# Step sizes from fp32 products in four column strips, two raw units ahead of the mixer, and single waits taken apart, in a one-core hybrid encoder layer

## The chip, the cores and the metric

The kernel runs on one core of a Trainium2 chip. The metric is the device time of one execution in microseconds (us), lower is better. Matrix products run on TensorE (PE), elementwise work on VectorE (DVE) and ScalarE (ACT), masks, small copies and some transfers on GpSimd (POOL), and the weight transfers are issued by SyncE (SP). TensorE's clock has two levels, 1.2 and 2.4 GHz; the profile gives the granted clock as a share of the higher one.

## What is computed

One layer for 512 new frames of a prompt and 8 streams of 16 frames, 640 columns (tokens) in all, in fp32:

```python
x = x + 0.5 * swiglu_1(rmsnorm(x))                        # FFN 1
u = rmsnorm(x); P = u @ w_in                              # one projection, split:
lru_x, lru_gate, z, xbc, dt_raw, gate_logits = split(P, [1024, 1024, 2048, 3072, 32, 2048])
y_lru = gelu(lru_gate) * rglru(causal_conv(lru_x))        # sequence scan, branch A
dt = softplus(dt_raw + ssd_dt_bias)                       # step sizes: 32 columns of P
y = ssd_scan(silu(causal_conv(xbc)), dt, ...)             # branch B, 4 groups of 8 heads
y = group_rmsnorm(y * silu(z))
m = sigmoid(gA) * (y_lru @ w_br_lru) + sigmoid(gB) * (y @ w_br_ssd)
x = x + m @ w_out
x = x + 0.5 * swiglu_2(rmsnorm(x)); out = rmsnorm(x)      # FFN 2
```

The conv histories and scan states of the prompt and of the streams are outputs too.

## The kernel before

The residual lies in SBUF as `resid`, 8 tiles of 128 features by 640 tokens. A **unit** of PE is one output tile: 128 output columns of a weight, 8 weight tiles, each product made three times in a fast fp32 format with the operands split in a high and a low part (`w_hi` by `x_hi`, `w_lo` by `x_hi`, `w_hi` by `x_lo`), twice for the two halves of 320 tokens: 48 matmuls. `unit(u, o, ...)` waits that the weights of unit u are split (`w_lo_done`) and that its PSUM pair is free. There are two pairs, `pu[0]` and `pu[1]`, used in turn: output o takes the pair of output o-2, and `open_out(o)` waits on `out_free` until that one is read out. ACT copies a loaded weight to `w_hi` and DVE subtracts it to get `w_lo` (`cut_weights`), two units ahead of use; `take` waits for an output and cuts the weights of the unit after the next. All engines run in program order, each its own; they meet at semaphores alone.

**Head of the mixer** (the stage that most of the change is in). After FFN 1, `x_hi` and `x_lo` hold the raw residual times the norm's gains, and `act_hi` and `act_lo` are to hold the normalised tiles. The PE order is: a unit for the 32 step-size columns (`U_DT`, of whose 128 output rows 32 are used) on the raw tiles, the fp32 sum of squares (`norm_sum`), the first gate unit `U_GL` and the first recurrent unit `U_LRU` (the conv input of LRU tile 0), both on raw tiles and scaled behind (`scale_raw`), transposes of the step sizes, the unit `U_LRU + 1` (GELU gate of tile 0) on normalised tiles, 26 transposes that only keep PE busy (`keep_busy`, whose output nobody reads), and then the units of tile 1. `norm_rstd` on ACT (Ln, then Exp) and `norm_scale` on DVE (a Newton step) make the factor `rstd`. DVE then makes 8 normalised tiles (`norm_tile`, with `norm_rest` for the low part; ACT's `norm_cut` the high part), and only after these ACT spreads the first recurrent output into `ext` (`to_ext`), and the first step of DVE's `convolve` frees its PSUM pair. `lru_gates(0)`, four fp32 products for the gates of tile 0, stands inside the unit of tile 1 after its fourth weight tile (`first_gates`); what follows from it on ACT and DVE up to `g_t` frees the pair of `U_LRU + 1`.

**Four groups of the scan.** In the table `FILL` other units stand between the steps of the scan: z gates, branch A (`bl`) and B (`br`) outputs, gates `gl` (A) and `gs` (B). The one buffer `gbuf` serves the gates: a gate is computed, combined, written to DRAM (`gate_spill`), and the next use waits for that. `LAST_UNITS` (`gl` 6, `gl` 7, `gs` 7) come behind the fourth group, then the last branch units.

**Start and end.** 13 `keep_busy` transposes stand ahead of the input transposes. In FFN 2 `norm_sum` stands after the first unit. At the very end DVE adds the second half of the last output to the residual, then takes four small steps for the row factors of the first half (`token_scale(0)`).

## Time and profile before

| | us |
|---|---|
| median of 3 runs | 1850.54 (1849.28 to 1850.76) |
| the profiled execution | 1850.2 |
| its span (first to last instruction) | 1848.3 |
| PE busy | 1831.8 |
| DVE busy | 1101.1 |
| ACT busy | 661.1 |

The span and what lies around it (1.9 us) make the profiled execution's time. A matmul's recorded time includes filling and draining the array, so PE shows as busy while it is merely latent; the distance from one start to the next tells its rate. Idle time of an engine counts where another waits for it.

### The profile page before, as it was taken

The numbers are of one execution on the slowest core, as the hardware profiler recorded it, in microseconds if no ns is written. First come the engines' busy times: TensorE is split into PE (matmuls) and PEld (weight loads), VectorE is DVE, ScalarE is ACT, GpSimd is POOL, SyncE is SP. The second block draws the span as 40 slices with busy tenths as digits, with TensorE's granted clock in tenths as the row PEclk, the third lists the DMA queues.
The fourth block names the chain that finished last, engine by engine and source line by source line (L and its number), as shares of the span: only waits on it lengthen the run. The fifth ranks groups of instructions, "written<-read, shape, count | busy, mean of one in ns | idle before, by whom it ended". The sixth has DMA issues, their size and how long they took to land.

```text
span 1848.3 us, 31161 instructions
## 1 busy us (share of the span) xinstructions
PE 1831.8 (99%) x12578; PEld 1782.3 (96%) x12578; DVE 1101.1 (60%) x1354; ACT 661.1 (36%) x878; POOL 130.3 (7%) x258
## 2 busy tenths in 40 slices
PE   9999999999999999999999999999999999999998
PEld 8999999999999999989989989998999999999998
DVE  6443444245787875787787887877754433442444
ACT  5221332123577752344244245243342212221224
POOL 4000000000011220111001101000200000000000
PEclk9999999999999999999999999999999999999999
DMA  5222222222422243353344335336622222222222
GB/s 150 79 68 78 69 79 68 80 70 70 137 63 81 70 142 113 111 170 97 109 149 128 102 114 160 108 98 216 203 59 82 77 75 73 79 68 79 69 67 91
DMA packets 273103, 185.09 MB, mean 100 GB/s; under 512 B 7341, under 2 KB 260469, under 8 KB 272769
## 3 DMA queue, kind: packets, MB, share of 16 engines
q1 hardware_dynamic: 239984, 129.52, 24.5%
q0 software_dynamic: 10240, 35.86, 6.2%
q10 hardware_dynamic: 22800, 18.62, 3.1%
q8 instruction: 55, 0.90, 0.2%
q14 instruction: 24, 0.19, 0.0%
HBM read 161.43 MB, written 22.53 MB: 100 GB/s over the span
## 4 chain that ended last, share of the span: by engine, by line
PE 91%; DVE 4%; ACT 2%; DMA 1%; issue 1%; ACTq 0%; POOL 0%; DVEq 0%; POOLq 0%
PE pu L659 84%; PE pn L895 1%; DMA gbuf<-gate_spill 1%; PE pn L788 1%; PE pn L937 1%; PE pn L918 1%; PE pn L912 1%; DVE w_lo L1501 1%; PE pn L949 0%; PE pn L884 0%; PE pu L970 0%; ACT w_hi L1035 0%; DVE squares L1495 0%; DVE x_lo L1495 0%; DVE bc L1495 0%
## 5 line engine op out<-in xcount | busy, mean ns | idle before, releaser
L1501 DVE TENSOR_TENSOR w_lo<-w_raw,w_hi 128x1024 fp32r<-128x1024 f32 x240 | 294.0, 1225 | 465.1 <-ACT w_hi L1035 463.6
L659 PE MATMUL pu<-act_hi,w_hi 128*128 128x320 f32 x1940 | 452.4, 314 | 4.6 <-DVE gbuf L1859 1.6
L659 PE MATMUL pu<-act_lo,w_hi 128*128 128x320 f32 x1940 | 443.0, 309 | 0.1
L659 PE MATMUL pu<-act_hi,w_lo 128*128 128x320 f32 x1940 | 442.3, 309 | 0.0
L1035 ACT ACTIVATE w_hi<-w_raw 128x1024 fp32r<-128x1024 f32 x240 | 253.7, 1057 | 515.9 <-PE pu L659 509.0
L659 PEld LDWEIGHTS pu<-act_hi,w_hi 128*128 128x128 f32 x1940 | 323.8, 188 | 20.3 <-issue 17.1
L659 PE MATMUL pu<-x_hi,w_hi 128*128 128x320 f32 x1440 | 328.9, 310 | 1.2 <-DVE ff_g L1557 0.7
L659 PE MATMUL pu<-x_lo,w_hi 128*128 128x320 f32 x1440 | 328.1, 309 | 0.0
L659 PE MATMUL pu<-x_hi,w_lo 128*128 128x320 f32 x1440 | 328.1, 309 | 0.0
L659 PEld LDWEIGHTS pu<-act_lo,w_hi 128*128 128x128 f32 x1940 | 324.8, 188 | 1.2 <-DVE act_lo L1566 0.6
L659 PEld LDWEIGHTS pu<-act_hi,w_lo 128*128 128x128 f32 x1940 | 325.0, 188 | 0.0
L659 PEld LDWEIGHTS pu<-x_hi,w_hi 128*128 128x128 f32 x1440 | 240.7, 188 | 2.3 <-DVE ff_g L1557 1.2
L659 PEld LDWEIGHTS pu<-x_lo,w_hi 128*128 128x128 f32 x1440 | 240.7, 188 | 0.0
L659 PEld LDWEIGHTS pu<-x_hi,w_lo 128*128 128x128 f32 x1440 | 240.7, 188 | 0.0
L1342 ACT ACTIVATE lmat<-lmat 128x1024 f32<-128x1024 f32 x20 | 21.2, 1060 | 134.4 <-DVE lmat L1952 134.4
L1074 ACT ACTIVATE act_hi<-ff_h 128x640 f32 (+1 forms) x44 | 32.5, 739 | 94.3 <-DVE ff_h L1564 94.3
L1071 ACT ACTIVATE ff_t<-ff_g 128x640 f32<-128x640 f32 x44 | 32.5, 739 | 91.8 <-DVE ff_g L1557 91.8
L659 PE MATMUL pu<-yn_hi,w_hi 128*128 128x320 f32 x256 | 62.5, 325 | 1.3 <-DVE w_lo L1501 1.2
L1566 DVE TENSOR_TENSOR act_lo<-ff_h,act_hi 128x640 f32 (+1 forms) x44 | 36.3, 826 | 45.5 <-ACT act_hi L1074 45.5
L659 PE MATMUL pu<-yn_lo,w_hi 128*128 128x320 f32 x256 | 58.4, 309 | 0.0
L659 PE MATMUL pu<-yn_hi,w_lo 128*128 128x320 f32 x256 | 58.2, 309 | 0.0
L1495 DVE SCALAR_TENSOR_TENSOR ff_a<-ff_t,ff_g 128x640 f32<-128x640 f32 x44 | 36.3, 825 | 35.4 <-ACT ff_t L1071 35.4
(337 smaller groups left out, 1882.4 us busy)
## 6 DMA issues: line engine op xcount, KB each, us to landing
w_raw<-in_ffn_w_up_dram SPq DMA_DIRECT2D x87, 512.0 KB, 3.8
w_raw<-in_w_in_dram SPq DMA_DIRECT2D x73, 512.0 KB, 3.9
w_raw<-in_ffn_w_down_dram SPq DMA_DIRECT2D x32, 512.0 KB, 3.9
da_rep<-e_spill POOLq DMA_DIRECT2D x20, 512.0 KB, 4.2
w_raw<-in_w_br_ssd_dram SPq DMA_DIRECT2D x16, 512.0 KB, 3.6
w_raw<-in_ffn_w_down_dram SPq DMA_DIRECT2D x16, 384.0 KB, 3.4
gate_spill<-gbuf ACTq DMA_DIRECT2D x18, 320.0 KB, 2.6
merged<-gate_spill POOLq DMA_DIRECT2D x8, 640.0 KB, 5.7
```

Of the source, the lines that this page charges most:

```text
L659: ins = pe.matmul(dst[:, h, :], w[:, side, c, :], a[:, k, h * HALF:(h + 1) * HALF], start=(at == 0), stop=(at == n - 1))
L788: ins = pe.matmul(pn[w][:, h, 0:HALF], w_gates[:, w, :], xc[:, h * HALF:(h + 1) * HALF], start=True, stop=True)
L895: ins = pe.matmul(pn[0][r:r + HD, 0, (h // 2) * P:(h // 2 + 1) * P], xd[:, h, :], lmat[:, h, :], start=True, stop=True)
L912: ins = pe.matmul(pn[0][:, 1, q * P:(q + 1) * P], ht[:, 2 * q:2 * q + 2, :].rearrange("n a b -> n (a b)"), xft(g, 5)[:, t * P:(t + 1) * P] ...
L918: pe.matmul(pn[1][:, 1, :], b_tok[:, :], xdd[:, :, :].rearrange("p h d -> p (h d)"), start=True, stop=True).then_inc(s["ssd_p"], 1)
L1035: act.activation(w_hi[:, side, :, :], w_raw[:, side, :, :], ACT.Copy).then_inc(s["w_hi_done"], 1)
L1071: act.activation(ff_t[:, :], ff_g[:, :], ACT.Tanh, scale=0.5).then_inc(s["ff_th"], 1)
L1074: act.activation(feature_tile(mid_hi, i), ff_h[:, :], ACT.Copy).then_inc(s["ff_hi"], 1)
L1342: act.activation(lmat[:, :, :], lmat[:, :, :], ACT.Exp).then_inc(s["ssd_a"], 1)
L1495: return dve.scalar_tensor_tensor(out=dst, in0=a, scalar=scalar, in1=b, op0=op0, op1=op1)
L1501: dve.tensor_tensor(w_lo[:, side, :, :], w_raw[:, side, :, :], w_hi[:, side, :, :].bitcast(F32), ALU.subtract).then_inc(s["w_lo_done"], 1)
L1566: dve.tensor_tensor(feature_tile(mid_lo, i), ff_h[:, :], feature_tile(mid_hi, i).bitcast(F32), ALU.subtract).then_inc(s["ff_lo"], 1)
```

## The change

1. The unit for the step sizes goes. In its place, 16 fp32 matmuls (`dt_unit`) multiply the 32 weight columns, scaled by the gains on POOL once during FFN 1, with `resid` itself: weight tile 4c + j writes PSUM rows 32j to 32j + 31, so four column strips of the array hold four partial sums. DVE scales all 128 rows; five fp32 products with four stacked identities (`dt_sum`) add the strips and transpose.
2. Both units of LRU tile 0 run on raw tiles. `norm_sum` moves into the gate unit, behind its seventh weight tile. The first unit on normalised tiles is that of LRU tile 1, with 4 filler transposes behind each of five of its weight tiles; `lru_gates(0)` stands after this unit. The 26 fillers and those at the start go.
3. `gs` gates: ACT's tanh frees the PSUM pair, not DVE's add behind it. `gl` 7 gets a buffer of its own, loaded early. In the last units DVE's work on `gl` 6 and `gl` 7 moves ahead. The first branch output of a scan step moves ahead of the four `xf` steps. The wait for the transfer of `hp_rows` moves one instruction back.
4. FFN: the first product with `rstd` goes ahead of a weight split, and in FFN 2 `norm_sum` moves behind the sixth weight tile of the first unit. At the end `token_scale(0)` goes ahead of the residual's second half.

```diff
@@ PE
-                            unit(uu, ou, 2, 2, 0, x_hi, x_lo, ready=cut)
-                        between()
+                            unit(uu, ou, 2, 2, 0, x_hi, x_lo, ready=cut, amid={5: between})
...
-            keep_busy(5)
             pe.wait_ge(s["g1_in"], 16)
             pe.transpose(pn[1][:, 0, 0:KT], g1_rows[:, :], ident[0:KT, 0:KT]).then_inc(s["g1_mm"], 1)
-            keep_busy(8)
...
-            unit(U_DT, O_DT, 1, 1, 0, x_hi, x_lo, ready=("xh_done", "xl_done", XH_RAW, 0))
-            norm_sum(SQ_MIX + KT)
-            unit(U_GL, O_GL, 1, 1, 0, x_hi, x_lo)
+            def dt_unit():
+
+                pe.wait_ge(s["dt_g"], 1)
+                for c in range(KT // 4):
+                    for h in range(2):
+                        for j in range(4):
+                            ins = pe.matmul(pn[1][HEADS * j:HEADS * (j + 1), h, 0:HALF], dt_weight[:, 4 * c + j, :],
+                                            resid[:, 4 * c + j, h * HALF:(h + 1) * HALF], start=(c == 0), stop=(c == KT // 4 - 1))
+                            if c == KT // 4 - 1 and h == 1:
+                                ins.then_inc(s["dt_mm"], 1)
+
+            unit(U_GL, O_GL, 1, 1, 0, x_hi, x_lo, ready=("xh_done", "xl_done", XH_RAW, 0),
+                 amid={6: lambda: norm_sum(SQ_MIX + KT)})
+            dt_unit()
             unit(U_LRU, O_LRU, 2, 2, 0, x_hi, x_lo)
-            pe.wait_ge(s["out_free"], O_DT + 1)
+            unit(U_LRU + 1, O_LRU + 1, 2, 2, 0, x_hi, x_lo)
+            pe.wait_ge(s["const"], N_CONST + 3)
+            pe.wait_ge(s["dt_rows"], 1)
             for t in range(NT):
-                ins = pe.transpose(pn[1][:, 0, t * HEADS:(t + 1) * HEADS], dt_raw[:, t * P:(t + 1) * P], ident[0:HEADS, 0:HEADS])
+                ins = pe.matmul(pn[1][:, 0, t * HEADS:(t + 1) * HEADS], dt_raw[:, t * P:(t + 1) * P], dt_sum[:, :], start=True, stop=True)
             ins.then_inc(s["dt_p"], 1)
-            unit(U_LRU + 1, O_LRU + 1, 2, 2, 0, act_hi, act_lo, ready=("xh_done", "xl_done", XH_MIX, 0),
-                 amid={4: lambda: keep_busy(5), 5: lambda: keep_busy(5)})
-            keep_busy(16)
...
-            unit(U_LRU, O_LRU, 2, 2, 1, act_hi, act_lo, amid={3: first_gates})
+            unit(U_LRU, O_LRU, 2, 2, 1, act_hi, act_lo, ready=("xh_done", "xl_done", XH_MIX, 0),
+                 amid={k: lambda: keep_busy(4) for k in range(2, 7)})
+            pe.wait_ge(s["dt_v"], 1)
+            lru_gates(0)
@@ ACT
-            norm_rstd(1, 1.0 / D_MODEL, between=lambda: take(U_DT, O_DT, 1, 1, 0))
+            norm_rstd(1, 1.0 / D_MODEL, between=lambda: take(U_GL, O_GL, 1, 1, 0))
...
+                act.wait_ge(s["out_free"], O_AT["gs", m])
                 act.activation(halves(gbuf[:, :]), out(O_AT["gs", m]), ACT.Tanh, scale=0.5,
-                               bias=v(V_BG + KT + m)).then_inc(s["gs_th"], 1)
+                               bias=v(V_BG + KT + m)).then_inc(s["out_free"], 1)
                 cut_behind(("gs", m))
-                freed(("gs", m))
+                act.wait_ge(s["gs_add"], m + 1)
@@ DVE
-                    def up_pair(i):
-                        take(uu, ou, 2, 2, i)
+                    def up_pair(i, first=False):
+                        take(uu, ou, 2, 2, i, not first)
                         dve.tensor_tensor(halves(ff_g[:, :]), halves(rstd[:, :]), out(ou), ALU.mult).then_inc(s["out_free"], 1)
+                        if first:
+                            cut_weights(uu + 2, 2, i)
...
                             else:
+                                token_scale(0)
                                 dve.wait_ge(s["out_ready"], O_FIN)
                                 stt(r, out(O_FIN - 1)[:, h, :], 0.25, r, ALU.mult, ALU.add).then_inc(s["out_free"], 1)
-                                token_scale(0)
...
-                    outputs(t)
-                    fill(behind[t][:-1])
                     held = behind[t][-1:]
-                    for name in held:
-                        begin(name)
+                    if t == NT - 2:
+                        outputs(t, lambda: begin(held[0]))
...
-            norm_scale(GROUPS + 1, 0.25 / 512)
+            norm_scale(GROUPS + 1, 0.25 / 512, amid=lambda: fill(LAST_UNITS[:1]))
             dve.wait_ge(s["rs_step"], 4 * (GROUPS + 1) + 4)
-            fill(LAST_UNITS[:1])
```

The change shows in the order at three places. **ACT, from the end of FFN 1 to the first conv input of the recurrent branch** (`w_hi` is the copy in `cut_weights`, `rtmp` the Ln, `act_hi` a `norm_cut`, `ext` the spreading of `U_LRU`'s output). Before:

```order
L1035 ACTIVATE w_hi<-w_raw 128x1024 [waits w_in0,out_ready]
L1056 ACTIVATE rtmp<-pn,eps_col 128x640 [waits sq_summed,ln_ready]
L1059 ACT_TABLE_LOAD
L1059 ACTIVATE rstd<-rtmp 128x640 [waits rs_act]
L1063 ACTIVATE act_hi<-squares 128x640 [waits xn_done] x2
L1035 ACTIVATE w_hi<-w_raw 128x1024 [waits w_in1,out_ready]
L1063 ACTIVATE act_hi<-squares 128x640 [waits xn_done]
L1165 ACTIVATE gbuf<-pu,vec 128x640 [waits raw_v]
L1063 ACTIVATE act_hi<-squares 128x640 [waits xn_done] x5
L1035 ACTIVATE w_hi<-w_raw 128x1024 [waits w_in0,out_ready]
L1174 ACTIVATE ext<-pu 128x40x16 [waits hist_in,raw_v]
```

And now:

```order
L1049 ACTIVATE w_hi<-w_raw 128x1024 [waits w_in0,out_ready]
L1070 ACTIVATE rtmp<-pn,eps_col 128x640 [waits sq_summed,ln_ready]
L1073 ACT_TABLE_LOAD
L1073 ACTIVATE rstd<-rtmp 128x640 [waits rs_act]
L1175 ACTIVATE gbuf<-pu,vec 128x640 [waits raw_v]
L1077 ACTIVATE act_hi<-squares 128x640 [waits xn_done] x2
L1049 ACTIVATE w_hi<-w_raw 128x1024 [waits w_in1,out_ready]
L1077 ACTIVATE act_hi<-squares 128x640 [waits xn_done] x6
L1187 ACTIVATE ext<-pu 128x40x16 [waits hist_in,raw_v]
```

The Ln still stands behind a weight copy that waits for the output of a unit; that unit was `U_DT` and is `U_GL` now, which holds `norm_sum` within it. `ext` stands behind all eight `act_hi`, as before.

**PE, the entry of the first unit of LRU tile 1.** Before, behind the last weight tile of `U_LRU + 1` of tile 0 and the last fillers:

```order
L659 MATMUL pu<-act_hi,w_hi 128x320 [waits xh_done]
L659 MATMUL pu<-act_hi,w_hi 128x320
L659 MATMUL pu<-act_hi,w_lo 128x320 x2
L659 MATMUL pu<-act_lo,w_hi 128x320 [waits xl_done]
L659 MATMUL pu<-act_lo,w_hi 128x320
L765 MATMUL pn<-ident 128x128 x16
L659 MATMUL pu<-act_hi,w_hi 128x320 [waits out_free,w_lo_done]
L659 MATMUL pu<-act_hi,w_hi 128x320
L659 MATMUL pu<-act_hi,w_lo 128x320 x2
```

Now, behind the raw unit `U_LRU + 1` of tile 0 and the five products with `dt_sum`:

```order
L668 MATMUL pu<-x_hi,w_lo 128x320 x2
L668 MATMUL pu<-x_lo,w_hi 128x320 x2
L823 MATMUL pn<-dt_sum,dt_raw 128x32 [waits dt_rows,const]
L823 MATMUL pn<-dt_sum,dt_raw 128x32 x4
L668 MATMUL pu<-act_hi,w_hi 128x320 [waits xh_done,out_free,w_lo_done]
L668 MATMUL pu<-act_hi,w_hi 128x320
L668 MATMUL pu<-act_hi,w_lo 128x320 x2
L668 MATMUL pu<-act_lo,w_hi 128x320 [waits xl_done]
L668 MATMUL pu<-act_lo,w_hi 128x320
```

The unit waits for `out_free` in both; what stood between (a unit on normalised tiles, 26 fillers) has moved ahead on raw tiles or gone.

**PE, the gates of tile 0** (`pn<-xc,w_gates`). Before, four weight tiles into the unit:

```order
L659 MATMUL pu<-act_lo,w_hi 128x320 x2
L659 MATMUL pu<-act_hi,w_hi 128x320 x2
L659 MATMUL pu<-act_hi,w_lo 128x320 x2
L659 MATMUL pu<-act_lo,w_hi 128x320 x2
L788 MATMUL pn<-xc,w_gates 128x320 [waits conv,wg_in,dt_v]
L788 MATMUL pn<-xc,w_gates 128x320 x3
L659 MATMUL pu<-act_hi,w_hi 128x320 x2
L659 MATMUL pu<-act_hi,w_lo 128x320 x2
```

Now:

```order
L668 MATMUL pu<-act_lo,w_hi 128x320
L773 MATMUL pn<-ident 128x128 x4
L668 MATMUL pu<-act_hi,w_hi 128x320 [waits xh_done]
L668 MATMUL pu<-act_hi,w_hi 128x320
L668 MATMUL pu<-act_hi,w_lo 128x320 x2
L668 MATMUL pu<-act_lo,w_hi 128x320 [waits xl_done]
L668 MATMUL pu<-act_lo,w_hi 128x320
L794 MATMUL pn<-xc,w_gates 128x320 [waits conv,wg_in,dt_v]
L794 MATMUL pn<-xc,w_gates 128x320 x3
L668 MATMUL pu<-act_hi,w_hi 128x320 [waits out_free,w_lo_done]
L668 MATMUL pu<-act_hi,w_hi 128x320
```

They have moved behind the whole unit and its last fillers, directly ahead of the unit `U_LRU + 1` of tile 1, which waits for `out_free`.

## Rows read from the trace of the kernel before

**Rows 1.** The page: busy time (share of the span) and instructions of each engine.

```profile
PE 1831.8 (99%) x12578; PEld 1782.3 (96%) x12578; DVE 1101.1 (60%) x1354; ACT 661.1 (36%) x878; POOL 130.3 (7%) x258
```

**Rows 2.** What PE waited for: us in total, times, longest us.

```profile
PE pu L659 <- DVE w_lo L1501: 2.4, 3, 1.2
...
PE pu L659 <- DVE gbuf L1859: 1.6, 3, 0.5
PE pu L659 <- DVE gbuf L1495: 0.8, 2, 0.6
PE pu L659 <- DVE ff_g L1557: 0.7, 1, 0.7
...
PE pu L659 <- DVE squares L1888: 0.5, 1, 0.5
PE pu L659 <- DVE acc_ssd L1882: 0.4, 1, 0.4
```

**Rows 3.** Timeline of PE, mixer head: start, us, engine, line, what, xcount, [idle before <-releaser].

```profile
482.19 0.46 PE L659 MATMUL pu<-x_hi,w_hi 128*128 128x320 f32 x2
...
489.23 1.24 PE L676 MATMUL pn<-rvar,ones 128*128 128x320 f32 x4
...
490.60 0.46 PE L659 MATMUL pu<-x_hi,w_lo 128*128 128x320 f32 x2
...
509.49 0.71 PE L765 MATMUL pn<-ident 128*128 128x128 f32 x5
509.95 0.54 PE L659 MATMUL pu<-act_hi,w_hi 128*128 128x320 f32 x2
...
513.69 1.91 PE L765 MATMUL pn<-ident 128*128 128x128 f32 x16
...
516.03 0.53 PE L659 MATMUL pu<-act_hi,w_hi 128*128 128x320 f32 x2 [0.43 <-DVE xc L1495]
...
519.63 2.31 PE L788 MATMUL pn<-xc,w_gates 128*128 128x320 f32 x8
...
525.67 0.53 PE L659 MATMUL pu<-act_hi,w_hi 128*128 128x320 f32 x2 [0.20 <-DVE g_t L1495]
```

**Rows 4.** Timeline of ACT, end of the unit `U_DT`.

```profile
489.42 1.06 ACT L1035 ACTIVATE w_hi<-w_raw 128x1024 fp32r<-128x1024 f32 x1 [0.80 <-PE pu L659]
490.56 0.80 ACT L1056 ACTIVATE rtmp<-pn,eps_col 128x640 f32<-128x640 f32 x1
```

**Rows 5.** Timeline of DVE, from `rstd` to the first conv step.

```profile
495.16 0.82 DVE L1495 SCALAR_TENSOR_TENSOR rstd<-rtmp,rstd 128x640 f32<-128x640 f32 x1
...
513.79 1.23 DVE L1501 TENSOR_TENSOR w_lo<-w_raw,w_hi 128x1024 fp32r<-128x1024 f32 x1 [0.55 <-ACT w_hi L1035]
515.00 2.73 DVE L1495 SCALAR_TENSOR_TENSOR xc<-ext,vec,xc 128x640 f32<-128x640 f32 x3
```

**Rows 6.** Timeline of PE: eight fp32 products in four column strips.

```profile
949.67 1.07 PE L949 MATMUL pn<-h_t,c_half 128*32 128x256 f32 x16
```

**Rows 7.** Timeline of PE: first fillers and input transposes.

```profile
1.99 1.33 PE L765 MATMUL pn<-ident 128*128 128x128 f32 x5 [1.99 <-POOL ones L453]
...
5.64 1.70 PE L776 MATMUL pu<-ident,x_rows 128*128 128x128 f32 x7
```

**Rows 8.** Busy time by stretch, end of the span: us, PE busy, PEclk, DMA share, GB/s.

```profile
1842.50:1844.80 2.30, 0.00 (x0) 1.00 1.00 406
1844.80:1848.30 3.50, 0.00 (x0) 0.51 0.73 287
```

**Rows 9.** Timeline of PE: entries of `gs` 7 and of the last branch units.

```profile
1274.45 0.56 PE L659 MATMUL pu<-act_hi,w_hi 128*128 128x320 f32 x2 [0.64 <-DVE w_lo L1501]
...
1282.98 0.56 PE L659 MATMUL pu<-yn_hi,w_hi 128*128 128x320 f32 x2 [1.22 <-DVE w_lo L1501]
```

**Rows 10.** Timeline of DVE: the four small steps of `token_scale(0)`.

```profile
1837.64 0.16 DVE L1622 RECIPROCAL fin<-fin 128x2 f32<-128x2 f32 x1
...
1838.03 0.36 DVE L1495 SCALAR_TENSOR_TENSOR fin<-fin 128x2 f32<-128x2 f32 x2
```

More of the change, by code:

```diff
@@ L45 @@
 U_FFN1, O_FFN1 = 0, PRE_OUTS
-U_DT, O_DT = U_FFN1 + FFN_UNITS, O_FFN1 + FFN_UNITS
-U_GL, O_GL = U_DT + 1, O_DT + 1
+U_GL, O_GL = U_FFN1 + FFN_UNITS, O_FFN1 + FFN_UNITS
 U_LRU, O_LRU = U_GL + 1, O_GL + 1
@@ L221, in layer @@
         eps_col = sb(ctx, "eps_col", [P, 1])
+        dt_sum = sb(ctx, "dt_sum", [P, HEADS])
         ln_col = sb(ctx, "ln_col", [P, 1])
@@ L377, in _ @@
             load_ffn(*FFNS[0], True)
-            load(0, U_DT, 1, 0, cols(W_IN, COL_DT))
             load(0, U_GL, 1, 0, cols(W_IN, COL_MIX))
@@ L1157, in _ @@
             ffn(U_FFN1, O_FFN1, 0, 0, act_hi, False)
-            norm_rstd(1, 1.0 / D_MODEL, between=lambda: take(U_DT, O_DT, 1, 1, 0))
+            norm_rstd(1, 1.0 / D_MODEL, between=lambda: take(U_GL, O_GL, 1, 1, 0))
+            act.wait_ge(s["raw_v"], 1)
+            act.activation(halves(gl_buf[0]), out(O_GL), ACT.Tanh, scale=0.5, bias=v(V_BG)).then_inc(s["gl_th"], 1)
             for k in (0, 1):
                 norm_cut(k)
-            take(U_GL, O_GL, 1, 1, 0)
-            norm_cut(2)
-            act.wait_ge(s["raw_v"], 1)
-            act.activation(halves(gl_buf[0]), out(O_GL), ACT.Tanh, scale=0.5, bias=v(V_BG)).then_inc(s["gl_th"], 1)
-            for k in range(3, KT):
+            take(U_LRU, O_LRU, 2, 2, 0)
+            for k in range(2, KT):
                 norm_cut(k)
@@ L1179, in lru_front, with head_open @@
             def lru_front(j, first=False):
-                take(U_LRU, O_LRU, 2, 2, j)
                 if first:
                     act.wait_ge(s["raw_v"], 2)
+                else:
+                    take(U_LRU, O_LRU, 2, 2, j)
                 to_ext(O_LRU, j, xc[:, :], j + (V_LCW + HIST * KT), j + V_LCB)
+            def head_open(j, first=False):
+                take(U_LRU + 1, O_LRU + 1, 2, 2, j)
+                if first:
+                    act.wait_ge(s["raw_v"], 3)
+                act.activation(halves(g_2[:, :]), out(O_LRU + 1), ACT.Square).then_inc(s["lru_a"], 1)
             def lru_head(j, last=False, first=False):
@@ L1191, in la @@
                     act.wait_ge(s["lru_a"], j * LA + step)
-                take(U_LRU + 1, O_LRU + 1, 2, 2, j)
-                act.activation(halves(g_2[:, :]), out(O_LRU + 1), ACT.Square).then_inc(s["lru_a"], 1)
+                if not first:
+                    head_open(j)
                 act.wait_ge(s["gates_mm"], j + 2)
@@ L1688, in _ @@
             ffn(U_FFN1, O_FFN1, 0, 0, act_hi, act_lo, False)
-            norm_scale(1, 1.0 / D_MODEL, between=lambda: cut_weights(U_DT + 2, 1, 0))
+            norm_scale(1, 1.0 / D_MODEL, between=lambda: cut_weights(U_GL + 2, 1, 0))
             dve.wait_ge(s["rs_step"], 1 * 4 + 4)
-            dve.wait_ge(s["out_ready"], O_DT + 1)
-            dve.tensor_tensor(halves(dt_raw[:, :]), out(O_DT)[0:HEADS], halves(rstd[0:HEADS, :]), ALU.mult).then_inc(s["out_free"], 1)
-            for k in range(3):
-                norm_tile(k)
-            cut_weights(U_GL + 2, 1, 0)
             scale_raw(O_GL)
-            norm_tile(3)
             dve.wait_ge(s["gl_th"], 1)
             dve.tensor_scalar(gl_buf[0], gl_buf[0], 1.0, None, ALU.add).then_inc(s["out_free"], 1)
-            for k in (4, 5):
+            dve.wait_ge(s["dt_mm"], 4)
+            dve.tensor_tensor(halves(dt_raw[:, :]), pn[1][:, :, 0:HALF], halves(rstd[:, :]), ALU.mult).then_inc(s["dt_rows"], 1)
+            for k in (0, 1):
                 norm_tile(k)
             scale_raw(O_LRU)
-            for k in (6, 7):
+            norm_tile(2)
+            cut_weights(U_LRU + 2, 2, 0)
+            for k in range(3, KT):
                 norm_tile(k)
```

80 lines of the change are left out of this document (58 added, 22 removed).

## The prediction

> **What bounds the kernel now.** I read the page's busy time first, then what PE waited for, then the timelines of PE, ACT and DVE at each place where PE waits or runs fillers. PE is busy 99% of the span [rows 1] and its waits sum to a few us [rows 2], so the first reading is that a unit taken off PE is worth its length. The timeline of the mixer head says otherwise for just the stretch that the change edits. A unit costs 7.04 us: the unit for the step sizes starts at 482.19 and `norm_sum` at 489.23 [rows 3]. From 482.19 to 516.03 PE has four units (28.2) and `norm_sum` (from 489.23 to 490.60 are 1.37 us, of which 0.29 is one pair of matmuls: 1.08), 29.2 us of work in a stretch of 33.8. The rest is fillers (two times 5 and 16, the last from 513.69) and a wait of 0.43 for `xc`, the first step of the convolution, which frees the PSUM pair of `U_LRU` [rows 3]. Here the bound is the chain `norm_sum`, Ln, Exp, `rstd`, eight normalised tiles, `ext`, `xc`, not PE. At 525.67 the next wait is for `g_t`, which follows from the gates at 519.63: gate products to next unit take 6.04 us, and PE has four weight tiles to run meanwhile [rows 3].
>
> **The step sizes.** The unit of 7.04 us goes. The 16 strip products are 320 columns wide; the nearest row is eight of 256 in four strips, 1.07 us [rows 6], so 1.07 x 2 x 1.25 = 2.7. Bounds: 2.1 if the fill counts once, and about 8.6 if the strips ran one behind another (four products of 320 took 2.15 to 2.31 [rows 3], 0.54 each). I take 2.6, as that row is the same pattern. Saved on PE: 4.4 us, but ahead of a chain that does not get shorter by it.
>
> **The chain, step by step.** ACT's Ln stands behind a weight copy of 1.06 us that waits for a unit's output: `w_hi` at 489.42, Ln at 490.56 [rows 4]. That unit is `U_GL` now and has `norm_sum` inside, so its output comes 1.08 later than that of `U_DT` did: Ln at 491.6, though its sum is there 0.9 us earlier than before. `rstd` then starts at 496.2 instead of 495.16 [rows 5]. From `rstd` to `xc` DVE took 19.0 us after the end of `rstd` at 495.98. Of its work one more scaling (0.74 to 0.82 us) comes in, and a wait for ACT's tanh on the gate, an operation of the length of the Ln, 0.80, that DVE must sit out since it now goes directly behind its scaling; what goes is the wait of 0.55 for `w_hi` and the split of 1.21 at 513.79 [rows 4, 5]. Sum -0.1 (bounds -0.9 if the tanh is hidden, +0.8 if ACT's `ext` comes later too). So `xc` starts at 516.0 and the pair is free at about 516.9: PE enters the first normalised unit at **517.0**, 0.95 later than before. PE's own work ahead of it ends at 482.19 + 3 x 7.04 + 1.08 + 2.6 + 0.6 for the five `dt_sum` products = 507.6. It stands idle for some 9.4 us. That is where the 4.4 us and the fillers' 26 transposes go: into a wait.
>
> **Behind the wait.** The normalised tiles are all there by 517.0, so the 20 new fillers cover nothing: five groups at 0.46 (the row of five takes 0.46 to the next matmul [rows 3]; four and the slower restart I take as the same), 2.3 us. The gates now stand behind eight weight tiles, not four: they start at 517.0 + 7.04 + 2.3 = 526.35, against 519.63, so **6.7 us later**. Who waits for them: ACT's two tanh, and the chain to `g_t`. The next unit of PE came 6.04 us behind the gates' start; it waits for that same chain, so it starts at 532.4 in place of 525.67. Before, PE filled this latency with the four weight tiles left; now it waits 3.7 us more. Behind it both kernels have the same work and PE is the bound within 0.3 us, so 6.7 us stay.
>
> **The clock.** The granted clock stands at 1.00 after PE's last work and at 0.51 (1.2 GHz) in the stretch from 1844.8 on, with PE idle since 1842.5 [rows 8]: 2.3 us of idleness were enough there. A wait of 9.4 us will do it too, and the unit behind it starts at 1.2 GHz. How long it stays there I take from the start: PE's first transposes stand at 1.99, and those from 5.64 to 7.34 still take 0.24 us each [rows 7], against 0.12 at 513.69 [rows 3]: at least 5.3 us at half rate. I take 5.6, half of which is lost: **2.8**. Bounds: 0 and, if the wait of 3.7 us drops it again, another 2.6.
>
> The Trainium skill (TensorE: Matmul & The Clock Gate, Part 4: PE-mode transpose) says that transposes do not count as PE activity for the clock. By it the start below would cost nothing and the forecast be 0.5 us lower; but the rows speak against it, since nothing but transposes had run when the early ones halved in length.
>
> **Elsewhere.** (a) Two waits for `w_lo` in the last units, 0.64 and 1.22 [rows 9], go, since DVE's splits for `gs` 7 and the first last branch unit move 1.7 and 4 us ahead and the gate buffer's round trip through DRAM no longer stands between; with the branch units behind, -2.2 (bounds -1.5, -2.5). (b) The first branch output ahead of four `xf` steps: the waits of 0.5 and 0.4 for `squares` and `acc_ssd` [rows 2] go, -0.9. (c) The three waits of 0.55 behind `gs` gates [rows 2] go, but at two of them PE then comes to the wait for the late `gl` gate (0.8 in two [rows 2]), whose release is a transfer that is issued no earlier: of the 1.6 some 0.3 are won, at the third, -0.3. (d) FFN 2: `norm_sum` 1.76 us earlier and `ff_g` ahead of a split; the wait of 0.7 [rows 2] and the restart go, -0.9 with FFN 1. (e) At the end four steps of about 0.7 us together [rows 10] had covered ACT's square of the second half; ahead of it they delay it, +0.35. (f) The start: without the 13 fillers the clock rises later, and some input transposes take 0.24, not 0.12; most of it lies beside DVE's copies: +0.5 (0 to 2). The POOL work (a transfer and a product during FFN 1, ahead of the residual's spill in its queue) lies over 100 us ahead of its use: 0. Sum **-3.5**.
>
> **Total:** 6.7 + 2.8 - 3.5 = +6.0. On the profiled execution's 1850.2 (its span 1848.3 and 1.9 around it; 0.3 below the median of the runs) that is **1856.2**.
>
> **The rivals.** A change under 0.2%, 3.7 us, is about what a measurement of this kernel can't tell from none; the bounds are 1846.8 and 1854.2.
> - *PE is the bound in the head too.* Then the wait at the first normalised unit would be under 1.5 us, as it is 0.43 now, the head would save 4.4 and about 1.1 of fillers, and the kernel would take 1850.2 - 4.4 - 1.1 - 3.5 = 1841.2. It decides at whether the pair of `U_LRU` is free at 507.6: for it speaks the 99%, against it that DVE has 19 us between `rstd` and `xc`. Some unseen quickening of that chain would be needed. 0.10.
> - *The stall comes, the clock stays up:* 1850.2 + 6.7 - 3.5 = 1853.4. Against it, rows 8. 0.12.
> - *The clock falls twice,* also in the wait behind the gates: 1858.8. The wait is longer than the one at the end of the span after which the clock stood lower. 0.24.
> - *The strips run one behind another:* the dt products take 8.6, `U_LRU`'s output is there at 506 and not 500, and DVE, which scales it at 501.6 in its order, waits 4.6: 1860.8. Rows 6 speak against it: eight products of 256 would have taken 3.4. 0.05.
> - *The stall is smaller by half* (tanh hidden, fillers and tiles overlapping the wait): about 1852. 0.07.
>
> My forecast, a stall with one fall of the clock, has 0.42. The 8 in 10 range takes in the second fall, the smaller stall in part, and the bounds of (a) and (f): 1852.0 to 1861.0. Faster 0.11 (the first rival), within 0.2% 0.20 (the second, the last, and the edge), slower 0.69.
>
> **What would show it.** On PE: an idle of 8 to 10 us ahead of the first unit on `act_hi`, released by `xc`; the gates 6 us or more later after the start of that unit than before; a second wait of 3 to 4 us released by `g_t`; matmul starts 0.27 apart behind the first wait, and a granted clock under 1.00. On ACT: Ln about 2 us behind the end of the sum. No waits over 0.3 for `w_lo` in the last units. The forecast is wrong if the first normalised unit starts before its tiles are done, if the strip products take over 4 us, or if the waits behind the `gs` gates hide more than their own length.

## The result and the profile after

The changed kernel takes **1853.79 us**, median of 20 runs (1852.65 to 1854.66), beside 1850.71 for the kernel before on the same chip (20 runs): 3.1 us slower, ratio 1.0016, 95% interval 1.001 to 1.0022. That lies within 0.2% by its middle. I had forecast 1856.2: the sign is right and the time is in my range, but the slowdown is half of what I named.

| | before | after |
|---|---|---|
| profiled execution, us | 1850.2 | 1853.21 |
| its span | 1848.3 | 1851.6 |
| PE busy | 1831.8 | 1825.7 |
| PE's two long waits in the mixer head | none | 8.64 and 3.72 |

The page's busy line, beside [rows 1]:

```profile
PE 1825.7 (99%) x12548; PEld 1776.9 (96%) x12548; DVE 1100.4 (59%) x1354; ACT 660.2 (36%) x877; POOL 132.8 (7%) x263
```

PE is busy for 6 us less and the kernel is longer: what left PE left it idle. What PE waited for, beside [rows 2] (us in total, times, longest; left out are 2.5 and 1.9 for the inputs at the very start, and, below, four of 0.6 and less):

```profile
PE pu L668 <- issue: 8.6, 1, 8.6
PE pu L668 <- DVE g_t L1539: 3.7, 1, 3.7
...
PE pn L972 <- ACT fs_tok L1436: 0.9, 1, 0.9
```

Of the waits of [rows 2] those for `gbuf`, `ff_g`, `squares` and `acc_ssd` are gone; the first two lines are the new ones. The timeline of PE in the head, beside [rows 3]:

```profile
490.07 2.36 PE L810 MATMUL pn<-resid,dt_weight 128*32 128x320 f32 x32
492.36 0.56 PE L668 MATMUL pu<-x_hi,w_hi 128*128 128x320 f32 x2
...
506.55 1.20 PE L823 MATMUL pn<-dt_sum,dt_raw 128*128 128x32 f32 x10
516.38 0.87 PE L668 MATMUL pu<-act_hi,w_hi 128*128 128x320 f32 x2 [8.64 <-issue]
517.05 0.73 PE L668 MATMUL pu<-act_hi,w_lo 128*128 128x320 f32 x2
517.59 0.73 PE L668 MATMUL pu<-act_lo,w_hi 128*128 128x320 f32 x2
...
522.27 0.60 PE L773 MATMUL pn<-ident 128*128 128x128 f32 x4
...
523.59 0.60 PE L773 MATMUL pn<-ident 128*128 128x128 f32 x4
...
527.56 2.32 PE L794 MATMUL pn<-xc,w_gates 128*128 128x320 f32 x8
533.60 0.53 PE L668 MATMUL pu<-act_hi,w_hi 128*128 128x320 f32 x2 [3.72 <-DVE g_t L1539]
...
542.25 2.31 PE L794 MATMUL pn<-xc,w_gates 128*128 128x320 f32 x8
```

The strips take 2.29 us from start to start. Groups of fillers stand 1.32 apart, where a weight tile alone takes 0.88. Behind the wait of 8.64 the pairs of matmuls stand 0.53 apart, not 0.29: half rate. The releaser of that wait has no name on PE; DVE's timeline gives it, beside [rows 5]: `xc`'s first step runs up to 516.3 and frees the pair.

```profile
495.72 0.83 DVE L1539 SCALAR_TENSOR_TENSOR rstd<-rtmp,rstd 128x640 f32<-128x640 f32 x1
496.64 0.83 DVE L1595 TENSOR_TENSOR pu<-pu,rstd 128x640 f32<-128x640 f32 x1
498.33 0.49 DVE L1742 TENSOR_SCALAR gbuf<-gbuf 128x640 f32<-128x640 f32 x1 [0.86 <-ACT gbuf L1175]
...
515.40 2.73 DVE L1539 SCALAR_TENSOR_TENSOR xc<-ext,vec,xc 128x640 f32<-128x640 f32 x3
```

ACT, beside [rows 4]: the Ln stands behind the weight copy that waits for the output of `U_GL`.

```profile
490.18 1.06 ACT L1049 ACTIVATE w_hi<-w_raw 128x1024 fp32r<-128x1024 f32 x1 [1.87 <-PE pu L668]
491.14 0.78 ACT L1070 ACTIVATE rtmp<-pn,eps_col 128x640 f32<-128x640 f32 x1
```

Busy time by stretch in the head (us, PE busy, weight loads, DVE, ACT, POOL, granted clock, DMA share, GB/s):

```profile
508.00:518.00 10.00, 1.62 (x6) 1.65 (x7) 9.67 (x12) 6.06 (x10) 0.21 (x1) 0.61 0.00 1
518.00:522.00 4.00, 4.00 (x23) 3.99 (x22) 2.81 (x5) 0.79 (x3) 0.00 (x0) 0.69 0.22 53
522.00:526.00 4.00, 4.00 (x32) 3.98 (x32) 0.00 (x0) 0.00 (x0) 0.00 (x0) 1.00 0.26 78
...
530.00:534.00 4.00, 0.40 (x3) 0.43 (x4) 2.02 (x3) 4.00 (x7) 1.60 (x3) 1.00 0.11 33
534.00:538.00 4.00, 4.00 (x18) 4.00 (x18) 3.37 (x4) 3.97 (x8) 0.21 (x1) 0.57 0.08 16
```

The clock falls **twice**: inside the first wait, and right behind the restart after the second. DVE is busy 9.67 of the first 10 us: it is the bound there.

I then followed how far the same weight copies on ACT (`w_hi`, one per unit) stand apart in the two traces. That gives an account by stage:

| stage | predicted | the two profiled executions |
|---|---|---|
| start (f) | +0.5 | -0.3 |
| stall in the head, without the clock | +6.7 | +6.3 |
| clock | +2.8 | +3.5 (1.94 + 1.53) |
| gates of tile 1 | 0 | -0.5 |
| scan groups (b, c) | -1.2 | -2.5 |
| last units (a) | -2.2 | -2.6 |
| FFN 2 (d) | -0.9 | -0.9 |
| end (e) | +0.35 | +0.4 |
| sum | +6.0 | +3.4 (the spans: +3.3) |

The head runs from its first unit to the gates of tile 1: 60.38 after, 50.60 before (532.79 - 482.19), 9.78 more. The clock's part is what a unit took beyond its work: 527.56 - 516.38 - 7.04 - 5 x 0.44 = 1.94, and 8.65 against 7.12 for the next unit with its restart.

Some of the second part comes back, which is the row "gates of tile 1": PE waited in the kernel before for `ea_col` ahead of the gates of tile 2, and the changed kernel, later there by the slow unit, has no such wait.

```profile
PE pn L788 <- ACT ea_col L1239: 0.3, 1, 0.3
```

From the gates of tile 1 to those of tile 3 are 34.69 us in the kernel before (532.79 to 567.48) and 34.15 in the changed one (542.25 to 576.40). So by this reading 0.5 of the clock's 3.5 us are won back. The traces bear it out as far as they go: runs 2 and 5, which have no second fall, have this wait, and runs 1, 3, 6 and 8, which have one, do not.

### The profile page after: what moved, and what is told of

Its sections match the earlier page's. It is cut to its first block and busy times, and to the rows that moved or that the text cites. A ratio compares the mean times of both kernels' runs of the same rounds, so it can differ in the third digit from the quotient of the medians.

```text
span 1851.6 us, 31111 instructions
## 1 busy us (share of the span) xinstructions
PE 1825.7 (99%) x12548; PEld 1776.9 (96%) x12548; DVE 1100.4 (59%) x1354; ACT 660.2 (36%) x877; POOL 132.8 (7%) x263
```

## Experiments

Each run has its own runs of the kernel before on the same chip (1850.34, 1850.46 and 1850.45 us in the three sets); "below" and "above" are against those. The kernels build on one another, so the edit is given against the one named.

**1. The fillers.** Changed kernel, without its 20 fillers.

```diff
-            unit(U_LRU, O_LRU, 2, 2, 1, act_hi, act_lo, ready=("xh_done", "xl_done", XH_MIX, 0),
-                 amid={k: lambda: keep_busy(4) for k in range(2, 7)})
+            unit(U_LRU, O_LRU, 2, 2, 1, act_hi, act_lo, ready=("xh_done", "xl_done", XH_MIX, 0))
```

> The changed kernel without the 20 filler transposes inside the first normalised unit. My theory: each group of four costs PE 0.44 us (matmul pairs stand 1.32 apart across a group, 0.88 per weight tile without) and hides nothing, since all tiles are there when the unit starts at 516.4. So gates start at 525.3 rather than 527.6, everything behind moves by 2.2: 1851.6 us, 0.9 above the kernel before. The wait of 3.7 for g_t stays, since it hangs on the gates alone. Rival: the fillers keep the clock from falling a third time or bring it up sooner; then the half-rate stretch behind 516.4 gets longer and the gain is under 1 us (1853 or more). Rival: the unit waits for its tiles, so that the fillers lie in waits: no gain at all, 1853.8.

Measured: 1852.65 us, 2.3 above (ratio 1.0014, 1.0005 to 1.0023); 0.8 less than the changed kernel's 3.1. In the trace the gates start 9.46 behind the unit, not 11.18, so 1.7 of the 2.2 are won in the head; half-rate matmuls last longer (until 522.2 from 517.06, against 520.5 from 516.38), and give back the rest. And at 1110 stands a wait that the changed kernel's trace does not have, 1.92 for `fs_tok`; more on it below. The fillers hide nothing, as forecast, but their price was only partly to be had back. The intervals do not separate 0.8 from 1.7.

**2. The gates back inside the unit**, and no fillers (the base of runs 5 and 6).

```diff
+            def first_gates():
+                pe.wait_ge(s["dt_v"], 1)
+                lru_gates(0)
+
             unit(U_LRU, O_LRU, 2, 2, 1, act_hi, act_lo, ready=("xh_done", "xl_done", XH_MIX, 0),
-                 amid={k: lambda: keep_busy(4) for k in range(2, 7)})
-            pe.wait_ge(s["dt_v"], 1)
-            lru_gates(0)
+                 amid={3: first_gates})
```

> The changed kernel with the gate products of tile 0 back inside the unit, behind its fourth weight tile as before, and without the fillers. My theory: the gates start at about 520.6, PE has four weight tiles to run meanwhile, the next unit starts about 6.1 behind the gates, at 526.8 rather than 533.6, and with the wait of 3.7 the second fall of the clock (1.7) goes: 8.4 less, 1845.4 us, 5 below the kernel before. Rival: the clock does not hang on that wait; the second fall comes all the same and the gain is 6.7 (1847.1). Rival: what holds g_t is DVE's chain behind the convolution and not the gates, so the next unit still starts near 533 less the fillers: 1851.6.

Measured: 1847.25 us, 3.1 below (ratio 0.9989, 0.998 to 0.9998). The timeline of PE in this kernel:

```profile
516.89 0.87 PE L668 MATMUL pu<-act_hi,w_hi 128*128 128x320 f32 x2 [8.64 <-issue]
...
522.55 2.31 PE L794 MATMUL pn<-xc,w_gates 128*128 128x320 f32 x8
...
528.59 0.53 PE L668 MATMUL pu<-act_hi,w_hi 128*128 128x320 f32 x2 [0.19 <-DVE g_t L1540]
...
535.70 2.31 PE L794 MATMUL pn<-xc,w_gates 128*128 128x320 f32 x8
```

6.2 us less than the changed kernel. The next unit comes 6.04 behind the gates' start again, with four weight tiles in between; the wait of 3.72 is 0.19, and the next unit takes 7.11, not 8.65: the second fall of the clock goes with the wait. The late gates with their fillers are so the largest part of the loss that a run takes away, though the first wait is twice as long; the gates' place was not run without the fillers. The gain was forecast at 8.4; 2.2 less came. In the trace the head is 7.1 shorter from the unit's entry to the gates of tile 1 (18.81 against 25.87); 0.5 of it goes again with the wait for `ea_col`, which is back (0.3), and a wait of 0.95 for `gbuf` at 962 is one that the changed kernel's trace does not have.

**3. Work for PE in the first wait.**

```diff
+            keep_busy(70)
             unit(U_LRU, O_LRU, 2, 2, 1, act_hi, act_lo, ready=("xh_done", "xl_done", XH_MIX, 0),
```

> The changed kernel with 70 more filler transposes in the wait ahead of the first normalised unit (8.4 us of the 9.1 between the step-size products and the unit). My theory: the unit starts at 516.4 as before, but with the clock at 1.00 from its first matmul, pairs 0.29 apart; the first of the two half-rate stretches (508 to 520.5) goes and with it 2.05: 1851.8 us. The second, behind the wait for g_t, stays. Rival: the price of the stall is the wait alone and the clock's fall costs nothing: 1853.8. Rival: transposes do not hold the clock; matmul pairs still stand 0.53 apart behind 516.4: 1853.8 too, but with a low granted clock in the trace.

Measured: 1852.33 us, 2.0 above (ratio 1.0012, 1.0003 to 1.0021), 1.1 less than the changed kernel. The timeline of PE in that wait:

```profile
507.45 7.84 PE L773 MATMUL pn<-ident 128*128 128x128 f32 x70
516.25 0.53 PE L668 MATMUL pu<-act_hi,w_hi 128*128 128x320 f32 x2 [0.97 <-issue]
```

The stretch 510 to 514 of the same kernel (the eighth column is the granted clock, 1.00):

```profile
510.00:514.00 4.00, 4.00 (x39) 4.00 (x38) 3.86 (x6) 2.17 (x4) 0.00 (x0) 1.00 0.02 4
```

Some 8 us more of PE work ahead of the first normalised unit cost nothing: it starts at 516.25. So the 4.4 us that the strips save lie under DVE's chain. The clock stays at 1.00 and the unit takes 9.32 to its gates, 0.08 over its work and fillers, not 1.94. But behind the wait for `g_t`, which stays, the next unit takes 9.46 and not 8.65. So the fall of the clock is a cost, and 0.8 of the gain went to a dearer second one: the clock was low for 5.2 us behind that restart (531.6 to 536.8), and for 3.4 in the changed kernel (534.1 to 537.5).

**4. All but the head** (the head's edits undone; start, gates, FFN, last units and end as changed).

```diff
-            unit(U_GL, O_GL, 1, 1, 0, x_hi, x_lo, ready=("xh_done", "xl_done", XH_RAW, 0),
-                 amid={6: lambda: norm_sum(SQ_MIX + KT)})
-            dt_unit()
+            unit(U_DT, O_DT, 1, 1, 0, x_hi, x_lo, ready=("xh_done", "xl_done", XH_RAW, 0))
+            norm_sum(SQ_MIX + KT)
+            unit(U_GL, O_GL, 1, 1, 0, x_hi, x_lo)
...
```

> The changed kernel with the head of the mixer as it was before (unit for the step sizes, one raw unit of the recurrent branch, 26 fillers, gates inside the unit): all that is left of the change is the start without fillers, the FFN and gate edits, the last units and the end. My prediction said -3.5 for these, 1847.2. Reading the two traces stage by stage gives more: start -0.3, the waits for acc_ssd, squares and gbuf in the scan groups -2.5 in all instead of -1.2, last units -2.6, FFN 2 -0.9, end +0.4, so about -6: 1844.7 us. Rival: part of that gain was only possible because the changed head had put the stages behind it in another phase with the transfers (an own slack of its late start); then with the old head it falls back towards -3.5, 1847.2.

Measured: 1845.64 us, 4.7 below (ratio 0.9975, 0.9965 to 0.9985). Between my -3.5 and the account's -6. **10. The same once more**, as control of run 9:

> The kernel with the old head and the late parts of the change once more, as the control beside the one with the old release of the gs gates, on the same chip. Expected as before: 4.7 us below the kernel before, and in its trace one or two waits for fs_tok or gbuf between 0.3 and 2, not necessarily in the groups where they were. If it came out near 3.5 below, my prediction's sum for the parts outside the head would stand.

Measured: 1845.09 us, 5.4 below (ratio 0.9969, 0.9957 to 0.998). Its profiled execution had a span of 1843.1, that of run 4 of 1844.7. The two traces of one kernel tell why. The waits on the timeline of PE from 900 to 1300 in run 4:

```profile
953.93 0.44 PE L957 MATMUL pn<-ident,fs_tok 128*128 128x128 f32 x2 [1.67 <-ACT fs_tok L1413]
...
1257.74 0.53 PE L661 MATMUL pu<-act_hi,w_hi 128*128 128x320 f32 x2 [1.06 <-DVE gbuf L1516]
```

The only one in the same stretch of run 10:

```profile
1256.23 0.53 PE L661 MATMUL pu<-act_hi,w_hi 128*128 128x320 f32 x2 [1.10 <-DVE gbuf L1516]
```

The timeline of ACT in run 4 shows what `fs_tok` waits for: it stands in ACT's program behind the fetch of the branch buffer, and that fetch behind the write of the gate before it (`gate_spill<-gbuf`, issued at 947.77).

```profile
947.77 0.35 ACTq L1326 DMA_DIRECT2D gate_spill<-gbuf  x1
948.16 2.72 ACTq L1427 DMA_DIRECT2D out_dram<-h_a  x2
951.22 2.23 ACTq L1279 DMA_DIRECT2D gbuf<-gate_spill  x1
953.49 0.38 ACT L1413 ACTIVATE fs_tok<-pn 128x256 f32<-128x256 f32 x1 [5.43 <-issue]
```

The 2.23 are not the transfer, which landed about 6 us after its issue, but the time that the issuing instruction held ACT. It was 1.71 in the changed kernel's trace and 0.83 in run 1's at the same place, and 0.60 in run 10:

```profile
951.16 0.60 ACTq L1279 DMA_DIRECT2D gbuf<-gate_spill  x1
951.80 0.39 ACT L1413 ACTIVATE fs_tok<-pn 128x256 f32<-128x256 f32 x1 [3.75 <-DMA gate_spill<-gbuf]
```

The fetch began at the same time in both (951.22 and 951.16), right behind the landing of the gate's write. So the write took equally long to land, and what differs is the issue of the fetch, by 1.63 us; PE waits 1.67 in run 4 and not at all there in run 10. Why it takes longer in one execution than in another is not shown. The Trainium skill (DMA: Bandwidth & Descriptors, Anatomy of one DMA) says that a transfer's semaphore wait is held by the issuing sequencer and not by the DMA engine. The rows agree, as run 10's `fs_tok` names the landing of `gate_spill` as its releaser; but in run 4 that wait is only 0.34 of the 5.43 us (950.88 to 951.22), and the issue of the two `out_dram` transfers (2.72) and of the fetch (2.23) are most of it.

**7. `fs_tok` ahead of the fetch**, on the kernel of run 4.

```diff
                 states_out(0)
+                from_state_copy(1)
                 if late[0] == "gl":
                     fetch_branch(late[1])
-                from_state_copy(1)
```

> On the kernel with the old head and the late parts of the change (1845.64 us, 4.7 below the kernel before): in the ACT queue the copy fs_tok of the second pair stands ahead of the transfer that fetches the branch buffer (which waits until the gate written before has landed in DRAM), not behind it. My theory: the change took PE's waits of 0.55 behind the gs gates away, and where the round trip of the buffer through DRAM is long (3 to 4.5 us, different from group to group and execution to execution) PE now waits for fs_tok (1.67 in one group of that kernel's trace, 0.85 in the changed kernel). With the copy ahead no wait for fs_tok is left; the one for gbuf (1.06 in one group) stays or grows: between 0.5 and 1.0 less, 1844.9 us. Rival: the wait only moves to gbuf, whose transfer comes as late as before: 1845.6. Rival: the fetch now stands behind a wait for PE and comes later: 1846.5.

Measured: 1844.58 us, 5.9 below (ratio 0.9967, 0.9955 to 0.9979). No wait for `fs_tok` is left in its trace; two for `gbuf` are (0.49 and 1.02). Against the mean of runs 4 and 10 it is 0.8 better, which the intervals do not separate from nothing. With the copy ahead of the fetch, ACT does no work of its own for 2.86 us ahead of it, not for 3.75 and more.

**9. The old release of the `gs` gates**, on the kernel of run 4.

```diff
-                act.wait_ge(s["out_free"], O_AT["gs", m])
...
-                               bias=v(V_BG + KT + m)).then_inc(s["out_free"], 1)
+                               bias=v(V_BG + KT + m)).then_inc(s["gs_th"], 1)
...
-                dve.tensor_scalar(gbuf[:, :], gbuf[:, :], 1.0, None, ALU.add).then_inc(s["gs_add"], 1)
+                dve.tensor_scalar(gbuf[:, :], gbuf[:, :], 1.0, None, ALU.add).then_inc(s["out_free"], 1)
```

> The kernel with the old head and the late parts of the change (4.7 us below the kernel before), but with the gs gates released as before: the PSUM pair comes free behind DVE's add, not behind ACT's tanh. It measures my term (c) alone. My prediction's theory: the three waits of 0.55 come back, but two of them only stand in place of the wait for the late gate buffer, so it costs 0.3 us: 4.4 below the kernel before. What the traces say now: the round trip of the buffer was no fixed wait (none in two groups of the changed kernel, 0.85 in the third), so most of the 1.65 comes back: 3.3 below the kernel before.

Measured: 1845.58 us, 4.9 below (ratio 0.9972, 0.9961 to 0.9983); 0.5 slower than its control, near my 0.3 and away from 1.65. What PE waited for in it:

```profile
PE pu L661 <- DVE gbuf L1888: 1.6, 3, 0.5
...
PE pn L957 <- ACT fs_tok L1412: 0.2, 1, 0.2
```

The three waits of 0.55 are back, 1.65 in sum, and the wait of 1.10 for the late gate buffer of run 10 is gone, with 0.2 for `fs_tok` in its place: the one stands largely in place of the other.

**5. The Ln first**, on the kernel of run 2.

```diff
-            norm_rstd(1, 1.0 / D_MODEL, between=lambda: take(U_GL, O_GL, 1, 1, 0))
+            norm_rstd(1, 1.0 / D_MODEL)
+            take(U_GL, O_GL, 1, 1, 0)
...
-            norm_scale(1, 1.0 / D_MODEL, between=lambda: cut_weights(U_GL + 2, 1, 0))
+            norm_scale(1, 1.0 / D_MODEL)
             dve.wait_ge(s["rs_step"], 1 * 4 + 4)
             scale_raw(O_GL)
+            cut_weights(U_GL + 2, 1, 0)
```

> On the kernel with the gates inside the unit (1847.25 us, 3.1 below the kernel before): ACT takes the output of U_GL and copies the weight behind it only after the Ln and Exp of the norm, and DVE splits that weight behind the scaling of U_GL. My theory: the chain from norm_sum to the first normalised unit is what PE waits for, and the weight copy that waits for U_GL's output stands in it. Ln then starts at about 489.4 rather than 491.1 (1.8 earlier), and DVE's split (1.2) fills the 0.86 that it waits for the tanh of the gate: the first normalised unit 2.6 earlier, 1844.6 us. Rival: the chain is held later by something else (the weight copy for U_LRU, the tiles' turn between ACT and DVE), then the Ln is early and the unit is not: 1847.2. Rival: the unit is earlier, but what lies behind waits for transfers that do not move: 1846 or more.

Measured: 1846.80 us, 3.7 below (ratio 0.9979, 0.997 to 0.9988), 0.6 better than run 2, which the intervals do not separate from nothing, where I had said 2.6. The Ln does start at 489.41, and the first normalised unit at 515.08, against 516.38 in the changed kernel whose head began within 0.03 us of the same time: 1.3. I had counted a gain twice: DVE's split of 1.22 had lain in its wait for ACT's Exp; moved behind, it fills the 0.86 but adds 0.36 to the path.

**6. The convolution between the tiles**, on the kernel of run 2: ACT's `to_ext` behind its third `norm_cut`, DVE's `convolve` and `dt_x` behind its fourth `norm_tile`.

```diff
+            norm_tile(3)
...
             convolve(xc[:, :], 0, 2, 0, O_LRU, V_LCW, KT)
...
+            norm_tile(4)
+            norm_tile(5)
+            scale_raw(O_LRU + 1)
+            for k in (6, 7):
+                norm_tile(k)
...
```

> On the kernel with the gates inside the unit (1847.25 us): the first recurrent output is spread and convolved between the fourth and the fifth normalised tile, so that its PSUM pair is free about 9 us earlier, the scaling of the second one comes ahead of the last two tiles. My theory: what releases the first normalised unit is the convolution's first step and not the tiles, so PE enters it right behind the step-size products, near 508, follows DVE tile by tile (1.7 us each), the gates lie in that unit for nothing, and the next unit waits for g_t until about 523.5, against 528.6: 5.1 less, 1842.1 us. No idle stretch of 8.6 is left on PE ahead of it. Rival: the work of ACT and DVE ahead of g_t is the same in sum, so that the next unit starts no earlier than 527: 1846 or more. Rival: the short runs of PE between tiles let the clock fall, and half-rate matmuls give back 2 or more: 1844.

Measured: 1844.60 us, 5.9 below (ratio 0.997, 0.9958 to 0.9982), 2.8 better than run 2. The wait of 8.64 is gone from its trace, and the unit of 528.59 starts at 523.93 in an execution that runs 0.55 behind run 2's from the start on: 5.2 earlier, as forecast. A wait of 3.96 for `g_t` stands ahead of it, and from it to the gates of tile 1 are 9.40, not 7.11: the clock takes 2.3 back. The rival with the clock had the right number (1844) and the wrong cause. It blamed the short runs of PE between the tiles, but through those the granted clock (again the eighth column) stayed at 1.00, and it fell in the wait for `g_t`:

```profile
510.00:514.00 4.00, 3.50 (x20) 2.82 (x19) 3.90 (x7) 1.01 (x2) 0.00 (x0) 1.00 0.01 2
...
520.00:522.00 2.00, 0.00 (x0) 0.00 (x0) 1.96 (x4) 1.00 (x2) 0.00 (x0) 1.00 0.07 17
522.00:524.00 2.00, 0.07 (x1) 0.10 (x1) 1.78 (x3) 2.00 (x4) 0.00 (x0) 0.54 0.87 245
```

**8. Runs 5, 6 and 7 together.**

> The three edits together on the kernel with the gates inside the unit: Ln ahead of the weight copy, convolution between the tiles, fs_tok ahead of the fetch. If the head is bound by the one chain through Ln, the tiles and g_t, the gains add: 2.6 + 5.1 + 0.7 below 1847.25, 1838.9 us, 11.6 below the kernel before. If PE becomes the bound in the head once the chain is 7 us shorter (its own work in the head ends at 507 plus 7.0 for the unit and 2.3 for the gates, 516.5), the floor is still under that, so I expect a wait for g_t of 3 to 4 us to be left. Rival: the two head edits overlap, since both only bring forward what stands behind DVE's tiles: 1841.5.

Measured: 1842.89 us, 7.6 below (ratio 0.9959, 0.9945 to 0.9973), where 11.6 had been forecast. The gains do add, but as they were measured: 0.6, 2.8 and 0.8 on run 2's 3.1 make 7.3. What was too large were the forecasts of the single edits. The timeline of PE around the wait that is left in the head:

```profile
518.00 0.47 PE L668 MATMUL pu<-act_lo,w_hi 128*128 128x320 f32 x2
522.41 0.87 PE L668 MATMUL pu<-act_hi,w_hi 128*128 128x320 f32 x2 [3.95 <-DVE g_t L1544]
523.08 0.73 PE L668 MATMUL pu<-act_hi,w_lo 128*128 128x320 f32 x2
```

**11. PE kept busy in that wait**, on the kernel of run 8.

```diff
+            pe.wait_ge(s["lru_a"], LA_TR)
+            keep_busy(20)
             unit(U_LRU + 1, O_LRU + 1, 2, 2, 1, act_hi, act_lo)
```

> On the fastest kernel so far (7.6 us below the kernel before): 20 filler transposes in PE's wait of 3.95 for g_t, behind ACT's reading of the first gate output. It measures the clock alone, since the wait's end does not move. My theory: the unit behind the wait starts with pairs 0.53 apart for some 3 us, which loses 1.5; with PE kept busy until about 1.5 ahead of it, the clock stays up and 1.4 us are won: 9.0 below the kernel before, 1841.4 us. Rival: the fillers end too early or are too light, the clock falls all the same: 7.6 below. Rival: the fillers reach past g_t and delay the unit: 7 or less below.

Measured: 1840.85 us, 9.6 below (ratio 0.9946, 0.9932 to 0.996). The same place on the timeline of PE:

```profile
517.67 2.40 PE L773 MATMUL pn<-ident 128*128 128x128 f32 x20
521.64 0.53 PE L668 MATMUL pu<-act_hi,w_hi 128*128 128x320 f32 x2 [1.57 <-DVE g_t L1546]
522.01 0.46 PE L668 MATMUL pu<-act_hi,w_lo 128*128 128x320 f32 x2
```

The wait counts as 1.57 now, since the transposes fill the rest. The second pair behind it takes 0.46 and not 0.73, and the unit 7.11 (to 528.75), against 8.42 in run 8. Nothing is computed by these 20 transposes, and yet the kernel is 2.0 us faster by the medians. The trace bears out 1.3 as the clock's, up to the gates of tile 1; 0.6 of these are lost again up to the gates of tile 3, as the wait for `ea_col`, absent in run 8, is back:

```profile
PE pn L794 <- ACT ea_col L1268: 0.4, 1, 0.4
```

The rest of the 2.0 has no cause in the traces: the two sets of runs are from two chips, and the two profiled executions are 0.8 apart before the head begins.

**12. DVE's weight split behind `g_t`**, on the kernel of run 11 (`cut_weights(U_LRU + r + 2, 2, j)` moved behind the product `g_t`).

> The same with DVE's split of a weight (1.2 us) behind g_t instead of ahead of g_q in the first recurrent head. My theory: g_t follows from the last normalised tile by DVE's own work, so the split is on the path: the next unit starts 1.2 earlier and PE's wait shrinks to 2.7: 10.1 below the kernel before, 1840.3 us. Rival: ACT is as late as DVE there (t_r, t_i and g_t end at 521.0, 0.4 ahead of DVE's start on g_t), so only 0.4 is won: 9.4 below. Rival: the weight split moved behind comes late for the unit that needs it and PE waits for w_lo: no gain.

Measured: 1840.02 us, **10.4 below** (ratio 0.9942, 0.9929 to 0.9956), the fastest of all. The unit does not start earlier, on the timeline of PE:

```profile
521.72 0.56 PE L668 MATMUL pu<-act_hi,w_hi 128*128 128x320 f32 x2 [1.47 <-DVE w_lo L1552]
```

The third rival had the wait right: the split is for this very unit, and PE waits for `w_lo` instead of `g_t`. The 0.8 are inside the intervals. In the trace 0.6 stand elsewhere: the wait for `ea_col` is gone, and from the gates of tile 1 to those of tile 3 are 34.14 us, not 34.76.

## Why the prediction was right or wrong, step by step

- **The step sizes** (2.6 for the strips): 2.29. Right; that the strips run one behind another fell with it (8.6).
- **The chain, and PE idle ahead of it.** Right. Ln 0.90 later from the start of the stage (I said 1.08), end of `rstd` to `xc` 18.85 (18.9), the unit entered 0.67 later (0.95), PE idle 8.64 (some 9.4). Run 3 shows that PE work ahead of that entry is free; run 6 that the pair's release sets it, not the tiles.
- **Behind the wait.** Right in mechanism and near in size: the fillers 2.2 (2.3), gates to next unit 6.04 (6.04), a wait of 3.72 (3.7). Stall without clock 6.3 (6.7). Run 2 shows the gates' place to be worth 6.2 together with the fillers and the second fall.
- **The clock falls once: this step failed.** It fell twice, 1.94 and 1.53; the second fall, to which I gave 0.24, comes with every wait of 3.7 to 4.0 for `g_t` here (the changed kernel and runs 1, 3, 6 and 8) and not where transposes fill part of that wait and leave 1.5 (runs 11 and 12). The first was mis-sized at 2.8, half of 5.6 us at half rate; behind the restart that stretch lasted 4.1 (516.38 to 520.5). By luck the two sum near the one: 3.5 against 2.8. The rival named for it, 1858.8, had 5.4 for the two.
- **The Trainium skill's rule** (TensorE: Matmul & The Clock Gate, Part 4: PE-mode transpose), by which transposes do not count as PE activity: I had set it aside for the rows, and the runs go against it, since the clock stood at 1.00 over stretches with nothing but transposes in run 3, and fillers alone kept it up in run 11. The start says the same: the input transposes go from 0.21 to 0.11 us apart at 8.5, before PE has run anything else.
- **Elsewhere, -3.5: mis-sized.** The same parts alone measure -4.7 and -5.4 (runs 4 and 10), and -5.9 in the account of the changed kernel's one execution. (a) gave 2.6, not 2.2; (f) gave about nothing, not +0.5 (the weight copy near 37 us stands between -0.5 and +0.7 off in the traces without the fillers at the start): I had said that without them the clock rises later, but the input transposes reach full rate at 8.5 us in both traces, and between 7.7 and 10.3 in those of the runs, which all leave these fillers out; (d) and (e) came as said. (b) and (c) sum to -2.5 in that execution against -1.2, but there I read one draw of a wait that varies: the same stretch gives -0.6 in run 4 and -2.1 in run 10. Run 9 against 10 puts (c) at 0.5 beside my 0.3, with intervals wider than the difference. The rest of the gap has no run of its own; (a), (b), (d), (e) and (f) were not undone one by one.
- **The range** held; the chance of 0.69 for slower by over 0.2% did not come true by the median (+0.17%). It hung on the sum of two large terms of opposite sign, +9.5 and -3.5, and 2.3 us more of the second is all that it takes to go from +6.0 to the bound of 3.7. In the account 2.4 came from there, and 0.5 more from the wait for `ea_col`, to which I had given nothing.
- **A sum of the first rival** does not come out of its rows: the 26 old fillers take 2.8 us and the 20 new ones 2.3, so that 0.5 would be saved by them and not 1.1. The forecast does not use it.

## What to carry to other kernels

Before taking a unit off the busiest engine, ask what releases the next unit: here PE was 99% busy and still had its chain of eight tiles and one convolution step to wait for. Work that another chain waits for (the gate products) must go ahead of independent work of the same engine, and that independent work fills the latency; the reverse order costs both the latency and, behind it, the clock. Where a wait of some 4 us is left, a few idle transposes in it can pay: here 1.3 us up to the gates of tile 1, of which the next wait took 0.6 again. So look behind the place of a gain for the wait that will take it.
